# Where the transposes and rotations stand among the input projections of a two-part, four-layer model

**Trace summary.** The page is one execution under the profiler, slowest core; times in us unless marked ns, Lnnn a source line. Parts: engine busy times, 40 slices in busy tenths (PEclk is TensorE's granted clock), DMA queues, the critical chain, the costliest instruction groups (busy, mean ns, idle before and its releaser), DMA issues.

```text
span 2277.8 us, 25106 instructions
## 1 busy us (share of the span) xinstructions
PE 2030.0 (89%) x9933; PEld 1528.5 (67%) x9933; DVE 1162.7 (51%) x1732; ACT 961.3 (42%) x1741; POOL 12.6 (1%) x28
## 2 busy tenths in 40 slices
PE   5999987899987999677799999899788888999997
PEld 1776555676565788455588888677545466888885
DVE  4623944633853322764655543442476656555433
ACT  3644644644654332454433222243465634232223
POOL 0100000000000000000000000000000000000000
PEclk8999979999879999888899999999998999999998
DMA  7431432222203332002233333324400022333331
GB/s 248 124 85 47 148 93 74 56 77 73 75 19 95 118 93 83 1 1 69 66 93 102 93 97 93 97 74 106 127 1 1 7 78 74 94 101 93 95 98 48
DMA packets 301265, 183.10 MB, mean 80 GB/s; under 512 B 17566, under 2 KB 292108, under 8 KB 299948
## 3 DMA queue, kind: packets, MB, share of 16 engines
q1 hardware_dynamic: 295165, 165.00, 25.1%
q10 hardware_dynamic: 4976, 14.36, 1.7%
q0 software_dynamic: 1008, 2.14, 0.3%
HBM read 179.21 MB, written 2.27 MB: 80 GB/s over the span
## 4 chain that ended last, share of the span: by engine, by line
PE 77%; DVE 14%; ACT 5%; issue 2%; DMA 1%; ACTq 0%; DVEq 0%; SPq 0%
PE PS L863 20%; PE PS L865 20%; PE PS L864 20%; PE PS L1018 3%; PE PS L1005 2%; PE PS L1033 2%; DVE SE L1991 2%; PE PS L1175 2%; DVE WLO L1928 1%; DVE X L1914 1%; DVE X L1897 1%; DVE TINY L2007 1%; ACT ETW L1540 1%; PE PS L1067 1%; PE PS L1079 1%
## 5 line engine op out<-in xcount | busy, mean ns | idle before, releaser
L863 PE MATMUL PS<-HI,WHI 128*128 128x512 f32 x1722 | 694.2, 403 | 92.5 <-DVE LO L1903 42.1
L864 PE MATMUL PS<-LO,WHI 128*128 128x512 f32 x1722 | 680.7, 395 | 0.0
L865 PE MATMUL PS<-HI,WLO 128*128 128x512 f32 x1722 | 680.6, 395 | 0.0
L1928 DVE TENSOR_TENSOR WLO<-RING,WHI 128x1024 fp32r<-128x1024 f32 (+3 forms) x275 | 318.8, 1161 | 560.9 <-ACT WHI L1414 560.9
L1414 ACT ACTIVATE WHI<-RING 128x1024 fp32r<-128x1024 f32 (+3 forms) x275 | 276.6, 1007 | 487.9 <-PE PS L865 463.2
L863 PEld LDWEIGHTS PS<-HI,WHI 128*128 128x128 f32 x1722 | 329.4, 191 | 188.0 <-issue 85.2
L865 PEld LDWEIGHTS PS<-HI,WLO 128*128 128x128 f32 x1722 | 329.5, 191 | 70.8
L864 PEld LDWEIGHTS PS<-LO,WHI 128*128 128x128 f32 x1722 | 330.4, 192 | 67.9 <-issue 2.2
L863 PE MATMUL PS<-HIDDEN,WHI 128*128 128x512 f32 x352 | 137.9, 392 | 0.6 <-PE PS L865 0.6
L865 PE MATMUL PS<-HIDDEN,WLO 128*128 128x512 f32 x352 | 137.0, 389 | 0.0
L864 PE MATMUL PS<-HIDDEN,WHI 128*128 128x512 f32 x352 | 136.9, 389 | 0.0
(11 more groups left out here) (316 smaller groups left out, 2183.6 us busy)
## 6 DMA issues: line engine op xcount, KB each, us to landing
RING<-in_ffn_w_up SPq DMA_DIRECT2D x88, 512.0 KB, 3.8
RING<-in_w_in SPq DMA_DIRECT2D x48, 512.0 KB, 3.9
RING<-in_w_mod SPq DMA_DIRECT2D x32, 512.0 KB, 4.4
RING<-in_ffn_w_down SPq DMA_DIRECT2D x32, 512.0 KB, 4.0
RING<-in_ev_w_in SPq DMA_DIRECT2D x30, 512.0 KB, 3.8
RING<-in_w_out SPq DMA_DIRECT2D x16, 512.0 KB, 4.6
RING<-in_od_w_in SPq DMA_DIRECT2D x15, 512.0 KB, 4.0
RING<-in_ffn_w_down SPq DMA_DIRECT2D x16, 384.0 KB, 3.4
```

The costliest lines, as they stand in the source:

```text
L863: mm(bank, WHI[i2][:, i, :], hi, start=(k == 0), stop=False)
L864: mm(bank, WHI[i2][:, i, :], lo, start=False, stop=False)
L865: return mm(bank, WLO[i2][:, i, :], hi, start=False, stop=last)
L1928: tt(WLO[i2][:, 0:nk, :], raw, WHI[i2][:, 0:nk, :], ALU.subtract).then_inc(me.signals(w_split), 1)
```

**Old kernel.**

- median of three runs: 2279.59 us (2271.86 to 2283.45)
- profiled execution, its own time / its span: 2279.59 us / 2277.8 us
- TensorE (PE) busy: 2030.0 us, 89% of the span
- VectorE (DVE) busy: 1162.7 us, 51%
- ScalarE (ACT) busy: 961.3 us, 42%
- chain that ended last: PE 77%; DVE 14%; ACT 5%; issue 2%; DMA 1%
- mean granted TensorE clock: 0.935 of full speed
- transposes of the "V" followers (L937): 104, of 272 ns, between 123.4 and 1619.8 us

**Computes.**

```python
def hybrid_layer(x, ...):                      # two of these, one after the other
    h = rms_norm(x, pre_gain) * (1.0 + scale) + shift
    proj = h @ w_in                            # 1024 -> 3088
    (aq, ak, av, ag, rq, rk, rv, rg, gq, gk, gv, gg, ga) = jnp.split(proj, IN_SPLITS, axis=-1)
    aq = apply_rotary(aq, ...); ak = apply_rotary(ak, ...)
    a_out = sliding_window_attention(aq, ak, av, sinks) * jax.nn.silu(ag)
    rq = apply_rotary(rq, ...); rk = apply_rotary(rk, ...)
    r_out = rms_norm(retention(rq, rk, rv)) * jax.nn.silu(rg)
    log_a = jax.nn.log_sigmoid(ga @ gla_gate_w + gla_gate_b) / GLA_GATE_NORMALIZER
    g_out = rms_norm(gated_linear_attention(gq, gk, gv, log_a), gla_norm_gain) * jax.nn.silu(gg)
    y = jnp.concatenate([a_out, r_out, g_out], axis=-1) @ w_out
    return x + gate * rms_norm(y, post_gain)

def even_mixer(x, w_in, w_out, ...):           # third layer
    qa, ka, va, hb = split_cols(x @ w_in, EVEN_SPLITS)
    o_a = rms_norm_2(diff_attention(qa, ka, va, ...), subln_g) * (1.0 - lam_init)
    o_b = dilated_mixture(hb.reshape(...), bias_table)       # three branches of q, k, v
    return jnp.concatenate([o_a, o_b], axis=-1) @ w_out

def odd_mixer(x, w_in, w_out, ...):            # fourth layer
    q_c, kv_c, gate_c, cq, ckv, k_rope = split_cols(x @ w_in, ODD_SPLITS)
    ...
    qd = rms_norm_2(cq, q_norm_g) @ w_uq       # 384 -> 8 heads of 64 + 32
    c = rms_norm_2(ckv, kv_norm_g)
    k_nope, v = c @ w_uk, c @ w_uv             # 256 -> 512 each
    o_d = mla_attention(qd[..., :D_NOPE], rope(qd[..., D_NOPE:], pos), k_nope, rope(k_rope, pos), v)
    return jnp.concatenate([o_c, o_d], axis=-1) @ w_out
```

**Change tried.**

`woven` goes. `followed` puts the followers into each group of jobs by itself: a follower still stands behind the next job of its group, but that of the last job of a group stands directly behind its own job. In `even_jobs` the V group of each branch moves behind its q and k jobs, and so the list now ends with one. In `mla_jobs` the order was two rope jobs, four value jobs, four key jobs, four query jobs; it becomes rope, query, key, value. The list of `odd_jobs` stays as it was. In stage `proj`, VectorE's memset of the tile for the gates moves from behind the eighth tile of the input to ahead of the first.

```diff
-        def woven(jobs):
-
-            got, due = [], []
-            for j in jobs:
+        def followed(jobs, follower):
+
+            got = []
+            for n, j in enumerate(jobs):
                 got.append(j)
-                got += due
-                due = [j.pop("then")(j)] if "then" in j else []
-            got += due
-            banks = [j for j in got if j["kind"] != "N"]
-            for n, j in enumerate(banks):
-                if "of" in j:
-                    j["back"] = n - next(k for k in range(n) if banks[k] is j["of"])
-                if j["kind"] == "C2":
-                    j["back"] = n - max(k for k in range(n) if banks[k]["kind"] == "C")
+                if n:
+                    got.append(follower(jobs[n - 1]))
+            got.append(follower(jobs[-1]))
+            for n, g in enumerate(got):
+                if "of" in g:
+                    g["back"] = n - max(k for k in range(n) if got[k] is g["of"])
             return got
...
         def turned_jobs(jobs):
 
-            return [dict(j, then=lambda of: dict(kind="V", chunks=[], of=of, by="act", how="turned", to=of["dst"])) for j in jobs]
+            return followed(jobs, lambda j: dict(kind="V", chunks=[], of=j, by="act", how=j.get("late", "turned"),
+                                                 to=j.get("to", j["dst"])))
 
         def turned_halves(jobs, cos, sin):
 
-            return [dict(j, how="halves", then=lambda of: dict(kind="N", chunks=[], of=of, cos=cos, sin=sin, by="dve", how="turn"))
-                    for j in jobs]
+            return followed([dict(j, how="halves") for j in jobs],
+                            lambda j: dict(kind="N", chunks=[], of=j, cos=cos, sin=sin, by="dve", how="turn"))
 
         def with_rope(jobs, rot, cos, sin):
 
-            return [dict(j, then=lambda of: dict(kind="R", chunks=[], of=of, rot=rot, cos=cos, sin=sin, by="dve")) for j in jobs]
+            return followed(jobs, lambda j: dict(kind="R", chunks=[], of=j, rot=rot, cos=cos, sin=sin, by="dve"))
...
-            return woven(jobs)
+
+            return jobs
...
             for br in range(3):
-                jobs += turned_jobs([feat(w, 2048 + 768 * br + 128 * i, src, z(BV + 2 * br + i)) for i in range(2)])
                 jobs += [feat(w, 1536 + 768 * br + 128 * i, src, z(BQ + 2 * br + i)) for i in range(2)]
                 jobs += [feat(w, 1792 + 768 * br + 128 * i, src, z(BK + 2 * br + i)) for i in range(2)]
-            return woven(jobs)
+                jobs += turned_jobs([feat(w, 2048 + 768 * br + 128 * i, src, z(BV + 2 * br + i)) for i in range(2)])
+            return jobs
...
-            jobs = turned_jobs([feat(wv, 128 * t, ksrc, z(MV + t), nk=2) for t in range(4)])
             jobs = with_rope([job("F", [[at(cols(wq, (4 * t + i) * 96 + 64, 32, 0, 3), 32 * i) for i in range(4)]],
-                                  src, z(QR + t)) for t in range(2)], ROT32, MROPE[:, 0, :], MROPE[:, 1, :]) + jobs
-            jobs += [feat(wk, 128 * t, ksrc, z(KN + t), nk=2) for t in range(4)]
+                                  src, z(QR + t)) for t in range(2)], ROT32, MROPE[:, 0, :], MROPE[:, 1, :])
             jobs += [job("F", [[at(cols(wq, (2 * t + i) * 96, 64, 0, 3), 64 * i) for i in range(2)]], src, z(QN + t))
                      for t in range(4)]
-            return woven(jobs)
+            jobs += [feat(wk, 128 * t, ksrc, z(KN + t), nk=2) for t in range(4)]
+            jobs += turned_jobs([feat(wv, 128 * t, ksrc, z(MV + t), nk=2) for t in range(4)])
+            return jobs
...
                     if s == "proj":
+                        nc.vector.memset(z(GAT), 1.0).then_inc(me.signals(gates_open), 1)
                         for k in range(KD + 1):
-                            if k == KD:
-                                nc.vector.memset(z(GAT), 1.0).then_inc(me.signals(gates_open), 1)
```

More of the change, by code:

```diff
@@ L484, in odd_jobs @@
                    sv_turned, gates_turned, wv_turned]
-            return woven(got)
+            banks = [j for j in got if j["kind"] != "N"]
+            for n, j in enumerate(banks):
+                if "of" in j:
+                    j["back"] = n - next(k for k in range(n) if banks[k] is j["of"])
+                if j["kind"] == "C2":
+                    j["back"] = n - max(k for k in range(n) if banks[k]["kind"] == "C")
+            return got
         def cmp_jobs():
```

**Forecast.** TensorE was taken to bound the kernel where the change acts. The terms 10.6 + 8.0 + 0.6 + 2.5 = 21.7 us gave 2301 us; with a little off for the clock, 2300 us, between 2289 and 2309.

**Effect.** The kernel now needs 1.1% more time.

After the change the kernel took 2306.97 us in the median of four runs (2300.82 to 2309.59), against 2281.52 us for the kernel before (2271.86 to 2284.85): a ratio of 1.0111, with a 95% interval from 1.0093 to 1.0129. It is slower by 25.5 us.

What follows compares the result with a forecast made beforehand.

Steps and rivals of the forecast that it cites:

- The waits at the ends of the rotary groups: In `proj`, low weights come behind VectorE's last follower: TensorE stands still 3.4 and 1.9 us, 10.6 us over two layers.
- The clock behind them: Granted clock was 0.935 in the mean; idle time may raise it behind these stages, so a little was taken off 2301 us.
- Transposes behind their own job: On TensorE, 1.6 us standing still each, once per `proj`, three times in `even_in`: 8.0 us; `even_in`'s last emptying adds 0.6 us.
- The second rotation and the end of `odd_up`: In `odd_up`, the second rotation waits for its own job and the stage ends with a transpose: 2.5 us, an estimate.
- The memset: It moves from one place of VectorE's chain of inputs to another: nothing.
- The way to end not slower: Clock gives back all standing still, or `odd_up` order gains several us and clock most of the rest: 2283 us.

**Why the prediction was right in its direction, and what it left out.**

The forecast was 2300 us, slower by some 20 us, out of a sum of 21.7; the kernel became slower by 25.5 us (2306.97 against 2281.52, ratio 1.0111, 1.0093 to 1.0129). **The main cause is the order of work on VectorE at the ends of the two rotary groups of `proj`.** There the last rotary embedding now stands ahead of the weights of the job after next: VectorE waits for ScalarE to copy the result, turns it, and only then makes the low part of the weights, while TensorE waits for them. With that order alone changed in the kernel before, the two `proj` stages grew by 8.1 and 8.7 us, and the kernel's time by a ratio of 1.0055 (1.0033 to 1.0076). With the transposes and the moved groups alone it was 1.0044 (1.0030 to 1.0059), 9.4 us in the touched stages. These intervals overlap; that the order on VectorE is the larger part is read from the stages of the traces. Together the two parts make 26.6 of the 26.9 us that these stages gained.

Point by point:

- **The waits at the ends of the rotary groups.** Forecast 3.4 and 1.9 us in each layer; the trace shows 3.60 and 2.15. The mechanism and the way to read it held: the end of the last rotary instruction plus one making of low weights (1.22 us), against the end of the job before.
- **The clock behind them.** This is the step that failed. The prediction counted the waits only, and took a little off because idle time might raise the clock. It does the opposite here: in the second layer the granted clock is 1.00 ahead of the wait of 3.60 us and 0.50 (1.2 GHz) in the 5.0 us behind it, where the matmuls take 0.63 us and not 0.39. When TensorE was kept busy with useless products in the same place, the clock stayed at 1.00. The Trainium skill, page "TensorE: Matmul & The Clock Gate", section "Part 1: The HAM clock gate (the "warmup" mystery)", says that the clock of TensorE is set by how busy it has lately been; the fall behind the wait, and its absence in the filled wait, agree with that. From one job's end to the next, the four waits of the two `proj` cost 5.5, 2.4, 6.4 and 2.4 us after the change, 16.7 in all, where 10.6 were forecast: 11.5 us of standing still, 4.3 of low clock behind the two longer waits (by so much the same two jobs were shorter with the useless products), and about 1 us that is left, put down to starting again.
- **Transposes behind their own job.** Forecast 1.6 us each. The wait is 1.37 us, and the two `proj` grew by 1.6 and 1.3 us in the run that changed the transposes alone. `even_in`, with three such waits and a last emptying, was forecast at 5.4 us and grew by 5.2.
- **The second rotation and the end of `odd_up`.** Forecast 2.5 us; the stage grew by 1.6 in the kernel after, and by 1.2 with this part alone. Its short jobs wait for split weights for 1.5 us in all, where it was 0.9.
- **The memset.** Forecast nothing. TensorE begins `proj` 0.71 and 0.63 us later in its stage. In the second layer 0.47 us of that stays. In the first it is gone by the third job, but in that execution 6 matmuls ran slowly at the start of the stage and not 13 as before; with the filled wait, where the memset stands in the same place, it was 13 again and 0.5 us stayed. No run moved the memset alone.
- **The way to end not slower**, that the clock gives the idle time back, did not come about where it can be tested: behind the longest of the waits the clock took time and gave none. Nor did the new order of `odd_up` gain anything.

So the terms measured 16.7 for the rotary groups, 8.2 for the transposes, 1.6 for `odd_up` and 0.4 for the memset, 26.9 us together; the forecast sum of 21.7 was low by the clock, and high by a little in `odd_up`. That 2300 us came as near as it did is due to the waits, which were read rightly; the microsecond taken off for the clock pointed the wrong way.

The trace of the kernel before could have shown the clock's price. At the start of `proj` in the second layer TensorE waits 5.83 us for its inputs, and the eleven matmuls behind that run at a granted clock of 0.50, with the DMA engines all but idle (after the timeline the stretches: length, TensorE's busy time and number of matmuls, clock, share and rate of the DMA engines):

```profile
413.14 0.76 PE L863 MATMUL PS<-HI,WHI 128*128 128x512 f32 x1 [5.83 <-DVE LO L1905]
413.71 0.63 PE L864 MATMUL PS<-LO,WHI 128*128 128x512 f32 x1
```

```profile
413.10:418.00 4.90, 4.86 (x11) 0.50 0.01 3
418.00:430.00 12.00, 12.00 (x54) 0.99 0.16 44
```

Open: between the two profiled executions, 2279.59 and 2312.08 us by their own time, 5.6 us lie outside the four touched stages, most of it in the attention stages. The first of these took between 119.3 and 125.5 us in five profiled executions with the same code, in no order that follows the change, so it is not put down to it. And with the order on VectorE alone changed, the timed rise of 11.5 us stands against 16.8 us in the two stages; the interval holds both.

**What to carry to other kernels.**

When engines walk one list in order, a follower placed directly behind its own job makes an engine wait for another one, and what that engine does next is late as well; look at what stands behind the moved work on the same engine, here the weights that the busiest engine needs. Leave one job of other work between a result and what reads it, across the borders of groups too. And price a new gap on TensorE by the row behind it as well as by its length, since the matmuls that come next may run at the lower clock, as they did here behind 3.6 us and did not behind 2.15.

**What the runs showed of the hardware that was not expected.**

A wait of 3.60 us in the midst of a stage that ran at a granted clock of 1.00 was followed by about 5 us at 0.50; eleven of the twelve matmuls there took 0.63 us each, against 0.39. In the first layer the low stretch came about 1 us after the end of the wait, 0.50 from 102.2 to 105.2 us. The gap filled with products of constants (3.60 us of them) left the clock at 1.00, and so did the two waits of 2.15 us.
